# Mean, variance and broadcast of the conv's norm one attention step later, and the last router tile one step sooner, in the middle chunks of a streaming encoder layer

## The chip, the core and the metric

The kernel runs as one program on one core of a Trainium2 chip. The metric is the time of one execution on the device in microseconds (us), lower is better. The kernel before takes 1924.71 us, the median of 3 runs (1922.03 to 1924.83).

## What is computed

One layer over 2048 tokens of width 1024, in fp32:

```
proj = LN(x) @ w_in + b_in               # conv value | conv gate | q (8 heads) | k (2) | v (2)
conv = silu(LN_512(dwconv31(a * sigmoid(g))))      # LN over the 512 channels: mean, variance, scale
attn = softmax with sinks, sliding window of 2 chunks of 64 tokens
x    = LN(alpha*x + concat(conv, attn) @ w_out + b_out)
x    = LN(alpha*x + HierMoE(x))          # router: x @ [w_rg | w_re], top 1 of 4 groups, top 2 of 8 experts
```

## The kernel before

**Tiling.** The sequence is cut into 4 chunks of 512 tokens (`T = 512`, `NCH = 4`), each of 4 tiles of 128 tokens. The first 925 us or so are the trunk; after it come the routing tables, the 32 experts and the last norm, which the change does not touch.

**A period.** The work of a period `c` mixes three chunks: the attention of chunk `c` in 8 steps of 64 tokens, the input projections of chunk `c + 1` (`gate_tile`, `a_tile`, `q_tile`, `k_tile`, `v_tile`: 24 matmuls of 128x512 each, line 736, but for v, line 761), and the output projection (`out_half`, line 807), second norm (`ln2`) and router of chunk `c - 1`. Periods 1 and 2 are written by `middle_period`; periods 0 and 3 have functions of their own. There is no planner: each engine has its own function with its own order written out by hand, and the engines meet only at semaphores. A step on TensorE is `scores(c, a)`, then other work with `attend(c, a - 1)` in it, then `p_transposes(c, a)` (line 787), which needs the softmax of the step from VectorE and ScalarE.

**The conv and its norm.** VectorE does the depthwise conv as 124 taps (31 taps by 4 channel tiles, line 1696, the first of each channel tile on line 1693) that are spread over two periods; `conv_end` does the last of them. Channel index 0 leads: its first 12 taps follow one another, from the 13th on the taps of two channel tiles alternate. Then comes a chain over four engines for the norm: `conv_mean` on TensorE (8 matmuls, line 828), `conv_centre` on VectorE (line 1753), `square` on ScalarE (line 1303), `conv_variance` on TensorE (32 matmuls of one column, line 837), `conv_var` on VectorE (line 1758), a power on GpSimd, `conv_diag` on VectorE, `conv_broadcast` on TensorE (line 843), `crs_evac` on ScalarE, `conv_scale` on VectorE (line 1773) and `silu` on ScalarE (line 1312). Mean and variance use the PSUM bank `TP[0]`, the broadcast `TP[1]`.

**The router.** For each of 4 tiles: `x2_transposes` (line 815, into both `TP` banks), `x2T_evac` on ScalarE (line 1246), `router` on TensorE (line 822, into `TP[0]`), `logits_evac` on ScalarE (line 1251). So the norm's chain and the router's tiles take turns with the two `TP` banks.

**Weights.** The 14 column tiles of `w_in` (1 MB each) come again in each period through a ring of 4 buffers. SyncE issues them in order; the fifth load of a period, for `gate_tile(c + 1, 2)`, stands behind the stores of the last tile of `ln2` (`store_x2(c - 1, 3)`, lines 390 and 391).

Of the kernel before, what the change touches and what calls it, by code (L numbers as in the profile page):

```python
# [65 lines left out]
def build(nc, x, ln_in_g, ln_in_b, w_in, b_in, w_dw, ln_conv_g, ln_conv_b, sinks, w_out, b_out,  # L66
          ln_mix_g, ln_mix_b, w_rg, b_rg, w_re, b_re, w1, w3, w2, ln_ffn_g, ln_ffn_b, out):
    ctx = ExitStack()
    with ctx:
# [643 lines left out]
        def _(pe):  # L713
# [105 lines left out]
            def router(c, j):  # L819
                pe.wait_ge(S["x2T_ready"], 2 * (4 * c + j) + 2)  # L820
                for k in range(KD):
                    m = pe.matmul(TP[0][:, 0:NR], x2T[:, k, :], wr[:, k, :], start=(k == 0), stop=(k == KD - 1))  # L822
                m.then_inc(S["lg_done"], 1)

            def conv_mean(c):
                pe.wait_ge(S["conv_st"], CW * CT * (c + 1))
                for ct in range(CT):
                    m = pe.matmul(TP[0][:, :], cmean[:, :], mix[c % 2][:, ct, :], start=(ct == 0), stop=(ct == CT - 1))  # L828
                m.then_inc(S["mean_done"], 1)
# [76 lines left out]
            def middle_period(c):  # L906
                pe.wait_ge(S["mixc_ready"], 4 * c)
                pe.wait_ge(S["o_ready"], 8 * c)
                pe.wait_ge(S["qk_ready"], 5 * (c + 1))
                out_half(c - 1, 0)  # L910
                scores(c, 0)
                if c == 1:
                    pe.wait_ge(S["crs_ready"], c)
                else:
                    pe.wait_ge(S["lg_ready"], 4 * (c - 1))
                x_transposes(c + 1, 0)
                pe.wait_ge(S["v_ready"], c + 1)
                out_half(c - 1, 1)
                pe.wait_ge(S["xT_ready"], 8 * (c + 1) + 2)
                x_transposes(c + 1, 1)  # L920
                p_transposes(c, 0)

                scores(c, 1)
                out_half(c - 1, 2)
                attend(c, 0)
                pe.wait_ge(S["xT_ready"], 8 * (c + 1) + 4)
                x_transposes(c + 1, 2)
                out_half(c - 1, 3)
                p_transposes(c, 1)

                scores(c, 2)
                pe.wait_ge(S["xT_ready"], 8 * (c + 1) + 6)
                x_transposes(c + 1, 3)
                pe.wait_ge(S["o_evac"], 8 * (c - 1) + 1)
                out_half(c - 1, 4)
                attend(c, 1)
                pe.wait_ge(S["o_evac"], 8 * (c - 1) + 2)
                out_half(c - 1, 5)
                pe.wait_ge(S["xT_ready"], 8 * (c + 2))
                x2_transposes(c - 1, 0)  # L940
                p_transposes(c, 2)

                scores(c, 3)
                pe.wait_ge(S["o_evac"], 8 * (c - 1) + 3)
                out_half(c - 1, 6)
                router(c - 1, 0)
                attend(c, 2)
                pe.wait_ge(S["o_evac"], 8 * (c - 1) + 4)
                out_half(c - 1, 7)
                p_transposes(c, 3)  # L950

                scores(c, 4)
                pe.wait_ge(S["o_evac"], 8 * (c - 1) + 6)
                gate_tile(c + 1, 0)
                attend(c, 3)
                pe.wait_ge(S["o_evac"], 8 * c)
                gate_tile(c + 1, 1)
                pe.wait_ge(S["lg_ready"], 4 * (c - 1) + 1)
                x2_transposes(c - 1, 1)
                router(c - 1, 1)  # L960
                pe.wait_ge(S["lg_ready"], 4 * (c - 1) + 2)
                conv_mean(c)
                p_transposes(c, 4)

                scores(c, 5)
                a_tile(c + 1, 0)
                attend(c, 4)
                a_tile(c + 1, 1)
                conv_variance(c)
                pe.wait_ge(S["cv_sum"], c + 1)  # L970
                x2_transposes(c - 1, 2)
                router(c - 1, 2)
                p_transposes(c, 5)

                scores(c, 6)
                pe.wait_ge(S["u_ready"], 4 * (c + 1) + 1)
                gate_tile(c + 1, 2)
                attend(c, 5)
                pe.wait_ge(S["u_ready"], 4 * (c + 1) + 2)
                gate_tile(c + 1, 3)  # L980
                conv_broadcast(c)
                p_transposes(c, 6)

                scores(c, 7)
                a_tile(c + 1, 2)
                attend(c, 6)
                a_tile(c + 1, 3)
                pe.wait_ge(S["crs_ready"], c + 1)
                pe.wait_ge(S["lg_ready"], 4 * (c - 1) + 3)
                x2_transposes(c - 1, 3)  # L990
                router(c - 1, 3)
                p_transposes(c, 7)
                q_tile(c + 1, 0)
                attend(c, 7)
                for g in range(1, GQ):
                    q_tile(c + 1, g)
                k_tile(c + 1)
                v_tile(c + 1)

            def last_period(c):  # L1000
# [18 lines left out]
                pe.wait_ge(S["o_evac"], 8 * (c - 1) + 2)  # L1019
                out_half(c - 1, 5)  # L1020
                attend(c, 1)
                pe.wait_ge(S["lg_ready"], 4 * (c - 1))
                x2_transposes(c - 1, 0)
                router(c - 1, 0)
# [95 lines left out]
            for c in range(1, NCH - 1):  # L1120
                middle_period(c)
# [95 lines left out]
        def _(act):  # L1217
# [155 lines left out]
            def middle_period(c):  # L1373
# [27 lines left out]
                pT_evac(c, 4)  # L1401

                exps(c, 5)
                act.wait_ge(S["lg_done"], 4 * (c - 1) + 2)
                square(c, 0)
                square(c, 1)
                o_evac(c, 4)
                square(c, 2)
                square(c, 3)
                act.wait_ge(S["var_done"], 4 * (c + 1))  # L1410
                x2T_evac(c - 1, 2)
                logits_evac(c - 1, 2)
                pT_evac(c, 5)

                exps(c, 6)
                o_evac(c, 5)
                sigmoid(c + 1, 2)
                sigmoid(c + 1, 3)
                crs_evac(c)
                pT_evac(c, 6)  # L1420

                exps(c, 7)
                o_evac(c, 6)
                x2T_evac(c - 1, 3)
                logits_evac(c - 1, 3)
                pT_evac(c, 7)
                silu(c)
                q_evac(c + 1, 0)
# [189 lines left out]
        def _(dve):  # L1618
# [218 lines left out]
            def middle_period(c):  # L1837
# [36 lines left out]
                ln2(c - 1, 3)  # L1874

                softmax_max(c, 5)
                conv_centre(c)
                softmax_norm(c, 5)
                glu(c + 1, 0)
                conv_taps(c + 1, 0, 4)  # L1880
                glu(c + 1, 1)
                conv_taps(c + 1, 4, 8)
                conv_var(c)

                softmax_max(c, 6)
                conv_taps(c + 1, 8, 12)
                softmax_norm(c, 6)
                conv_diag(c)
                conv_taps(c + 1, 12, 26)

                softmax_max(c, 7)
                conv_scale(c)
                softmax_norm(c, 7)
                glu(c + 1, 2)
                conv_taps(c + 1, 26, 32)
                glu(c + 1, 3)
                conv_taps(c + 1, 32, 60)
                if c + 2 < NCH:
                    ln1(c + 2, 0)
                    ln1(c + 2, 1)  # L1900
# [338 lines left out]
```

## Time and profile before

| | |
|---|---|
| median of 3 runs | 1924.71 us (1922.03 to 1924.83) |
| the profiled execution, its own time | 1925.0 us |
| its span, first to last instruction | 1923.1 us |
| mean granted clock of TensorE | 0.923 |
| TensorE (PE) busy | 1658.4 us, 86% |
| VectorE (DVE) busy | 1323.8 us, 69% |
| ScalarE (ACT) busy | 798.0 us, 41% |
| GpSimd (POOL) busy | 376.5 us, 20% |

Times of rows count from the start of the span. The granted clock is 1.00 at full speed (2.4 GHz) and 0.50 at the lower level (1.2 GHz). PEld is TensorE's loading of weights, which runs beside PE. In brackets behind a row of a timeline stands the idle time of the engine before it and what ended it. Period 1 runs from about 320 to 531 us, period 2 from about 531 to 732 us.

### The profile page before, as it was taken

How to read it: one execution, taken by the hardware profiler on the slowest of the kernel's cores; microseconds unless marked ns; L12 is line 12 of the kernel's file. 1: busy time of each engine (PE TensorE's matmuls, PEld its weight loads, DVE VectorE, ACT ScalarE, POOL GpSimd, SP SyncE). 2: the span in 40 equal slices, each digit the busy share in tenths (PEclk: the TensorE clock that was granted, in tenths of full speed). 3: DMA queues.
4: the chain of work that ended last, by engine and by line, in shares of the span. 5: the costliest groups of instructions: out<-in, count | busy, mean ns of one | idle time of the engine just before them, and what ended most of it. 6: DMA issues, size and time to landing. Idle time of an engine off the chain costs nothing.

```text
span 1923.1 us, 23013 instructions
## 1 busy us (share of the span) xinstructions
PE 1658.4 (86%) x7569; PEld 1283.7 (67%) x7570; DVE 1323.8 (69%) x1780; ACT 798.0 (41%) x1374; POOL 376.5 (20%) x331
## 2 busy tenths in 40 slices
PE   1793799989998999889279999999999999999950
PEld 1682577568855885554168888888888887788840
DVE  3488978986779677533769754775474788474937
ACT  2323333422242321231067653564353677364736
POOL 3213002300330000000122321122121213122228
PEclk9996889998998899779589999999999999999975
DMA  6873325223421434112449795879585999678966
GB/s 199 268 250 142 120 89 196 101 107 107 154 102 69 150 121 153 66 44 77 153 141 367 258 310 176 282 246 306 174 282 161 365 371 375 191 260 285 363 192 263
DMA packets 145867, 386.46 MB, mean 201 GB/s; under 512 B 17486, under 2 KB 27887, under 8 KB 138638
## 3 DMA queue, kind: packets, MB, share of 16 engines
q1 hardware_dynamic: 131662, 334.31, 47.7%
q0 software_dynamic: 14144, 51.39, 11.2%
q8 instruction: 33, 0.54, 0.1%
q14 instruction: 28, 0.23, 0.0%
HBM read 312.27 MB, written 73.40 MB: 201 GB/s over the span
## 4 chain that ended last, share of the span: by engine, by line
PE 67%; DVE 16%; DMA 7%; issue 4%; POOL 4%; ACT 3%; SPq 1%; DVEq 0%; ACTq 0%; POOLq 0%
PE bank L736 13%; PE bank L1164 8%; PE bank L1166 8%; PE bank L1165 8%; DVE big L1696 7%; PE bank L807 6%; DMA arena<-in_w_dram 6%; PE bank L1179 4%; PE bank L1181 4%; PE bank L1180 4%; PE bank L1145 2%; PE bank L761 2%; PE bank L822 1%; PE bank L828 1%; POOL rf L709 1%
## 5 line engine op out<-in xcount | busy, mean ns | idle before, releaser
L1696 DVE SCALAR_TENSOR_TENSOR big<-big,cols 128x512 f32<-128x512 f32 x480 | 350.6, 789 | 3.1
L2137 DVE TENSOR_TENSOR rest<-arena,high 128x1024 fp32r<-128x1024 f32 x256 | 300.4, 1221 | 52.3 <-ACT high L1537 52.1
L1164 PE MATMUL bank<-high,xeh 128*128 128x512 f32 x768 | 305.9, 398 | 16.1 <-DVE xel L2129 16.1
L1166 PE MATMUL bank<-high,xel 128*128 128x512 f32 x768 | 301.1, 392 | 0.0
L1165 PE MATMUL bank<-rest,xeh 128*128 128x512 f32 x768 | 300.5, 391 | 0.0
L1537 ACT CAST high<-arena 128x1024 fp32r<-128x1024 f32 x256 | 253.5, 1052 | 76.9 <-DVE big L2116 38.0
L736 PE MATMUL bank<-xTh,ring 128*128 128x512 f32 x832 | 273.7, 405 | 5.1 <-DVE xTl L1641 5.1
L807 PE MATMUL bank<-arena,big 128*128 128x512 f32 x512 | 230.9, 605 | 1.6 <-ACT big L1312 1.6
L736 PEld LDWEIGHTS bank<-xTh,ring 128*128 128x128 f32 x832 | 162.0, 195 | 45.5 <-DVE xTl L1641 5.8
L1164 PEld LDWEIGHTS bank<-high,xeh 128*128 128x128 f32 x768 | 145.4, 189 | 46.9 <-issue 18.1
L807 PEld LDWEIGHTS bank<-arena,big 128*128 128x128 f32 x512 | 96.9, 194 | 115.6 <-issue 113.8
L736 PE MATMUL bank<-xTl,ring 128*128 128x512 f32 x416 | 166.2, 399 | 0.0
L1166 PEld LDWEIGHTS bank<-high,xel 128*128 128x128 f32 x768 | 145.0, 189 | 31.1
L1165 PEld LDWEIGHTS bank<-rest,xeh 128*128 128x128 f32 x768 | 145.6, 190 | 29.2
L580 POOL TENSOR_TENSOR rs<-ve,mhalf 128x1 f32<-128x1 f32 x32 | 33.1, 1034 | 652.9 <-DVE ve L1656 396.8
L1179 PE MATMUL bank<-high_w,heh 128*128 128x512 f32 x384 | 154.4, 402 | 3.3 <-DVE rest L2181 3.3
L2181 DVE TENSOR_TENSOR rest<-arena,high_w 128x1024 fp32r<-128x1024 f32 x128 | 148.2, 1221 | 7.8 <-ACT high_w L1580 7.8
L1181 PE MATMUL bank<-high_w,hel 128*128 128x512 f32 x384 | 150.7, 392 | 0.0
L1180 PE MATMUL bank<-rest,heh 128*128 128x512 f32 x384 | 150.5, 392 | 0.0
L1580 ACT CAST high_w<-arena 128x1024 fp32r<-128x1024 f32 x128 | 124.9, 1056 | 4.5 <-DMA arena<-in_w_dram 4.5
L2155 DVE TENSOR_TENSOR big<-big,bank 128x512 f32<-128x512 f32 x48 | 32.9, 685 | 124.6 <-PE bank L1166 124.6
L662 POOL DMA_INDIRECT big<-x_d,idx x48 | 49.9, 1039 | 312.4 <-PE bank L1145 307.0
(207 smaller groups left out, 2376.9 us busy)
## 6 DMA issues: line engine op xcount, KB each, us to landing
arena<-in_w_dram SPq DMA_DIRECT2D x96, 2048.0 KB, 14.8
ring<-wi_d SPq DMA_DIRECT2D x42, 1024.0 KB, 4.9
wi_d<-ring SPq DMA_DIRECT2D x14, 1024.0 KB, 5.9
big<-in_x_dram SPq DMA_DIRECT2D x16, 512.0 KB, 4.9
res_d<-big SPq DMA_DIRECT2D x16, 512.0 KB, 3.1
arena<-res_d SPq DMA_DIRECT2D x16, 512.0 KB, 5.6
x_d<-arena SPq DMA_DIRECT2D x16, 512.0 KB, 2.7
sum_d<-arena SPq DMA_DIRECT2D x16, 512.0 KB, 3.6
```

The costliest lines, as they stand in the source:

```text
L736: m = pe.matmul(dst, w[:, a, :], b_[:, k, :], start=(k == 0 and j == 0), stop=(k == KD - 1 and j == 2))
L807: m = pe.matmul(PR[i % 4][:, :], mt[:, k % CT, j * P:(j + 1) * P], wout[:, k, n * 512:(n + 1) * 512], start=(k == 0), stop=(k == KD - 1))
L1164: pe.matmul(dst[:, :], xeh[:, k, :], wh13[s][w][:, k, :], start=(k == 0), stop=False)
L1165: pe.matmul(dst[:, :], xeh[:, k, :], wl[s][w][:, k, :], start=False, stop=False)
L1166: m = pe.matmul(dst[:, :], xel[:, k, :], wh13[s][w][:, k, :], start=False, stop=(k == KD - 1))
L1179: pe.matmul(YB[n][:, :], heh[:, f, :], wh2[:, f, c0], start=(f == 0), stop=False)
L1180: pe.matmul(YB[n][:, :], heh[:, f, :], wl[s][2][:, f, c0], start=False, stop=False)
L1181: m = pe.matmul(YB[n][:, :], hel[:, f, :], wh2[:, f, c0], start=False, stop=(f == KE - 1))
L1537: act.copy(wh13[s][w][:, 2 * q:2 * q + 2, :], we[s][w][:, 2 * q:2 * q + 2, :])\
L1696: m = dve.scalar_tensor_tensor(mix[c % 2][:, ct, :], u[:, ct, k:k + T], w, mix[c % 2][:, ct, :], ALU.mult, ALU.add)
L2137: dve.tensor_tensor(wl[s][w][:, k2, :], we[s][w][:, k2, :], f32(wh13[s][w][:, k2, :]), ALU.subtract)\
L2181: dve.tensor_tensor(wl[s][2][:, q, :], we[s][2][:, q, :], f32(wh2[:, q, :]), ALU.subtract)\
```

## The change

In the middle periods alone, three orders are rewritten. On TensorE, `conv_mean` goes from the end of step 4 to the end of step 5, behind the third router tile (index 2) instead of ahead of it; `conv_variance` from step 5 to step 6, `conv_broadcast` from step 6 to step 7, and the fourth router tile (index 3) from step 7 to step 6, behind the variance. ScalarE's squares, `crs_evac`, `x2T_evac` and `logits_evac` follow, and so do VectorE's `conv_centre`, `conv_var`, `conv_diag` and `conv_scale`; the taps of the next chunk are cut up anew around them and stay the same in number and order. Two waits for `crs_ready` are placed anew, since the last router tile no longer waits for it.

```diff
@@ TensorE, middle_period
-                if c == 1:
-                    pe.wait_ge(S["crs_ready"], c)
-                else:
-                    pe.wait_ge(S["lg_ready"], 4 * (c - 1))
+                pe.wait_ge(S["crs_ready"], c)
+                pe.wait_ge(S["lg_ready"], 4 * (c - 1))
                 x_transposes(c + 1, 0)
...
                 x2_transposes(c - 1, 1)
                 router(c - 1, 1)
-                pe.wait_ge(S["lg_ready"], 4 * (c - 1) + 2)
-                conv_mean(c)
                 p_transposes(c, 4)
 
                 scores(c, 5)
                 a_tile(c + 1, 0)
                 attend(c, 4)
                 a_tile(c + 1, 1)
-                conv_variance(c)
-                pe.wait_ge(S["cv_sum"], c + 1)
+                pe.wait_ge(S["lg_ready"], 4 * (c - 1) + 2)
                 x2_transposes(c - 1, 2)
                 router(c - 1, 2)
+                pe.wait_ge(S["lg_ready"], 4 * (c - 1) + 3)
+                conv_mean(c)
                 p_transposes(c, 5)
 
                 scores(c, 6)
...
                 gate_tile(c + 1, 3)
-                conv_broadcast(c)
+                conv_variance(c)
+                pe.wait_ge(S["cv_sum"], c + 1)
+                x2_transposes(c - 1, 3)
+                router(c - 1, 3)
                 p_transposes(c, 6)
 
                 scores(c, 7)
                 a_tile(c + 1, 2)
                 attend(c, 6)
                 a_tile(c + 1, 3)
-                pe.wait_ge(S["crs_ready"], c + 1)
-                pe.wait_ge(S["lg_ready"], 4 * (c - 1) + 3)
-                x2_transposes(c - 1, 3)
-                router(c - 1, 3)
+                conv_broadcast(c)
                 p_transposes(c, 7)
@@ TensorE, last_period
                 attend(c, 1)
+                pe.wait_ge(S["crs_ready"], c)
                 pe.wait_ge(S["lg_ready"], 4 * (c - 1))
@@ ScalarE, middle_period
                 exps(c, 5)
-                act.wait_ge(S["lg_done"], 4 * (c - 1) + 2)
+                o_evac(c, 4)
+                x2T_evac(c - 1, 2)
+                logits_evac(c - 1, 2)
+                pT_evac(c, 5)
+
+                exps(c, 6)
                 square(c, 0)
                 square(c, 1)
-                o_evac(c, 4)
+                o_evac(c, 5)
+                sigmoid(c + 1, 2)
+                sigmoid(c + 1, 3)
                 square(c, 2)
                 square(c, 3)
                 act.wait_ge(S["var_done"], 4 * (c + 1))
-                x2T_evac(c - 1, 2)
-                logits_evac(c - 1, 2)
-                pT_evac(c, 5)
-
-                exps(c, 6)
-                o_evac(c, 5)
-                sigmoid(c + 1, 2)
-                sigmoid(c + 1, 3)
-                crs_evac(c)
+                x2T_evac(c - 1, 3)
+                logits_evac(c - 1, 3)
                 pT_evac(c, 6)
 
                 exps(c, 7)
                 o_evac(c, 6)
-                x2T_evac(c - 1, 3)
-                logits_evac(c - 1, 3)
+                crs_evac(c)
                 pT_evac(c, 7)
@@ VectorE, middle_period
                 softmax_max(c, 5)
-                conv_centre(c)
                 softmax_norm(c, 5)
                 glu(c + 1, 0)
                 conv_taps(c + 1, 0, 4)
                 glu(c + 1, 1)
-                conv_taps(c + 1, 4, 8)
+                conv_taps(c + 1, 4, 10)
+                conv_centre(c)
+
+                softmax_max(c, 6)
+                conv_taps(c + 1, 10, 14)
+                softmax_norm(c, 6)
+                conv_taps(c + 1, 14, 22)
                 conv_var(c)
 
-                softmax_max(c, 6)
-                conv_taps(c + 1, 8, 12)
-                softmax_norm(c, 6)
+                softmax_max(c, 7)
                 conv_diag(c)
-                conv_taps(c + 1, 12, 26)
-
-                softmax_max(c, 7)
-                conv_scale(c)
+                conv_taps(c + 1, 22, 24)
                 softmax_norm(c, 7)
                 glu(c + 1, 2)
-                conv_taps(c + 1, 26, 32)
+                conv_taps(c + 1, 24, 32)
                 glu(c + 1, 3)
-                conv_taps(c + 1, 32, 60)
+                conv_taps(c + 1, 32, 36)
+                conv_scale(c)
+                conv_taps(c + 1, 36, 60)
```

## Rows read from the trace of the kernel before

**Rows 1.** Busy us by stage: PE, PEld, DVE, ACT, POOL; PEclk; DMA share, GB/s.

```profile
320.00:531.00 211.00, 200.32 (x903) 142.12 (x903) 167.75 (x271) 61.75 (x167) 36.79 (x18) 0.94 0.36 131
531.00:732.00 201.00, 190.04 (x871) 135.11 (x871) 154.41 (x258) 61.91 (x168) 18.71 (x11) 0.94 0.31 114
```

**Rows 2.** Waits of TensorE, 320 to 930 us: total, times, longest.

```profile
PE bank L828 <- DVE big L1696: 16.1, 3, 5.7
```

**Rows 3.** Timeline of TensorE in period 1: start, us, operation, count.

```profile
409.24 1.98 PE L822 MATMUL bank<-wr,arena 128*128 128x36 f32 x16 [0.86 <-ACT arena L1246]
416.95 5.37 PE L828 MATMUL bank<-big,cmean 128*128 128x512 f32 x8 [5.74 <-DVE big L1696]
440.39 1.97 PE L815 MATMUL bank<-ident,arena 128*128 128x128 f32 x8 [0.27 <-DVE cve L1758]
465.10 0.60 PE L787 MATMUL bank<-ident,big 128*128 128x128 f32 x4
478.18 1.03 PE L815 MATMUL bank<-ident,arena 128*128 128x128 f32 x8
481.80 1.09 PE L787 MATMUL bank<-ident,big 128*128 128x128 f32 x4
522.61 7.08 PE L807 MATMUL bank<-arena,big 128*128 128x512 f32 x16
```

**Rows 4.** Timeline of TensorE in periods 0 and 2.

```profile
234.27 3.70 PE L828 MATMUL bank<-big,cmean 128*128 128x512 f32 x8 [2.45 <-DVE big L1696]
...
618.98 6.74 PE L828 MATMUL bank<-big,cmean 128*128 128x512 f32 x8 [5.74 <-DVE big L1696]
```

**Rows 5.** Timeline of VectorE in period 1.

```profile
405.95 10.86 DVE L1696 SCALAR_TENSOR_TENSOR big<-big,cols 128x512 f32<-128x512 f32 x14
420.51 1.28 DVE L1661 SCALAR_TENSOR_TENSOR arena<-arena,rs,big 128x1024 f32<-128x1024 f32 x1 [0.51 <-POOL rs L580]
423.69 0.69 DVE L1723 TENSOR_REDUCE mx<-bank 128x4 f32<-128x512 f32 x1 [1.89 <-PE bank L775]
467.71 2.49 DVE L1773 TENSOR_TENSOR big<-big 128x512 f32<-128x512 f32 x4
478.43 0.75 DVE L1668 SCALAR_TENSOR_TENSOR big<-bank,cols,big 128x512 f32<-128x512 f32 x1 [1.53 <-issue]
522.81 0.69 DVE L1712 TENSOR_TENSOR big<-bank,bv_b 128x512 f32<-128x512 f32 x1 [5.29 <-PE bank L761]
```

**Rows 6.** Granted clock (PEclk) of stretches in periods 1 and 2, columns as in rows 1.

```profile
413.00:417.00 4.00, 0.05 (x1) 0.08 (x1) 3.82 (x7) 0.00 (x0) 0.00 (x0) 0.57 0.00 0
437.50:454.00 16.50, 15.56 (x65) 14.39 (x65) 5.36 (x12) 3.84 (x14) 1.01 (x1) 0.50 0.12 49
482.00:485.00 3.00, 3.00 (x10) 2.51 (x10) 3.00 (x5) 2.23 (x4) 0.00 (x0) 0.50 0.13 49
642.00:656.00 14.00, 12.83 (x54) 11.76 (x54) 3.46 (x10) 3.43 (x13) 1.01 (x1) 0.51 0.07 29
680.00:686.00 6.00, 5.22 (x38) 4.58 (x37) 5.61 (x9) 2.81 (x5) 0.00 (x0) 1.00 0.50 178
```

**Rows 7.** Chain of work that ended last, in order of time, in period 1.

```profile
465.70 0.89 PE bank L775 x8
466.60 5.48 PE bank L736 x24
482.89 6.63 PE bank L736 x24
```

**Rows 8.** SyncE's ring loads of line 425, issues from 421 to 434 us.

```profile
L425 SPq DMA_DIRECT2D ring<-wi_d x3: 320/779/1194, 422.7 to 429.2; - x3
...
DMA to landing us min/median/max: 7.5/7.7/9.2
```

**Rows 9.** Timeline of ScalarE in period 1.

```profile
426.40 0.21 ACT L1286 ACTIVATE es<-sk 128x4 f32<-128x4 f32 x1
459.17 1.28 ACT L1258 ACT_TABLE_LOAD   x1
```

More of the change, by code:

```diff
@@ L1403, in middle_period @@
                 exps(c, 5)
-                act.wait_ge(S["lg_done"], 4 * (c - 1) + 2)
-                square(c, 0)
-                square(c, 1)
                 o_evac(c, 4)
-                square(c, 2)
-                square(c, 3)
-                act.wait_ge(S["var_done"], 4 * (c + 1))
                 x2T_evac(c - 1, 2)
@@ L1415, in middle_period @@
                 exps(c, 6)
+                square(c, 0)
+                square(c, 1)
                 o_evac(c, 5)
@@ L1418, in middle_period @@
                 sigmoid(c + 1, 3)
-                crs_evac(c)
+                square(c, 2)
+                square(c, 3)
+                act.wait_ge(S["var_done"], 4 * (c + 1))
+                x2T_evac(c - 1, 3)
+                logits_evac(c - 1, 3)
                 pT_evac(c, 6)
```

## The prediction

> **What bounds the kernel now.** I read the busy time by stage first. In the two middle periods TensorE is busy for 200 of 211 us and 190 of 201 us, VectorE for 168 and 154 us [rows 1]. So in these stages the time is TensorE's work, the speed at which it is clocked, and its few waits; VectorE has some 45 us to spare in each. The view of TensorE's waits says which waits these are. The longest is that of the conv's mean (line 828) for VectorE's last taps (line 1696): 16.1 us in three places, 5.7 us at most [rows 2]. The timelines put one of 5.74 us into period 1 and one of 5.74 us into period 2 [rows 3, 4]; the rest is in period 3, whose order stays. The cause is in VectorE's timeline: the last 14 taps run until 416.8 us without a gap [rows 5], while TensorE ended the second router tile at 411.2 us [rows 3] and stands in order before the mean.
>
> Then I read the granted clock. It falls to one half while TensorE waits (0.57 from 413 to 417 us) [rows 6], and the mean that follows runs its 8 matmuls in 5.37 and 6.74 us in periods 1 and 2, where the same 8 take 3.70 us in period 0 at full clock [rows 3, 4]. It is at one half again from the variance until into the next projection tile: 16.5 us in period 1 and 14 us in period 2 [rows 6]. What TensorE does there is short work, the 32 one-column matmuls, 8 transposes, 16 router matmuls of 36 columns, 4 transposes and the scores, for which it is nearly always busy (15.6 of 16.5 us). A third place is the last router tile of period 1 (478 to 482 us), behind which the clock is 0.50 for 3 us; at the same place of period 2 it stays at 1.00 [rows 6].
>
> **The change, part by part.** Since TensorE is the path, I price what its own queue no longer waits for, and then ask of each other engine whether it is in time at the new places.
>
> (1) The wait before the mean. The taps end at 416.8 us. In the new order TensorE goes from 411.2 us into p_transposes(4), scores(5), a projection tile, attend and a second tile. The same five stand, at full clock, between p_transposes(6) at 465.10 and the router's transposes at 478.18 us [rows 3]: 13.1 us. Then comes the third router tile, 3.6 us (478.18 to 481.80) [rows 3], and only then the mean, at 427.9 us even if nothing of this is slowed. That is 11 us after the last tap, so the wait is gone: 5.74 us in each of two periods.
>
> (2) The mean at full clock. It then follows dense work and a router tile. I take 3.70 us for it: 1.67 us less in period 1, 3.04 us less in period 2.
>
> (3) A new wait ahead of the mean, for the copy of the logits of the third tile, since both use one bank. The nearest wait of this kind, for VectorE's small sum before line 815, is 0.27 us [rows 3], the one for the larger x2T copy 0.86 us [rows 3]. The copy is of 36 columns and so nearest to the first: I take 0.4 us, between 0.3 and 0.9. It can't be a gain.
>
> (4) The last router tile leaves the end of step 7, where it was followed by 3 us at half clock in period 1. The next projection tile takes 6.63 us there against 5.48 [rows 7], the four transposes 1.09 us against 0.60 [rows 3]. So 1.6 us less in period 1, nothing in period 2, where the clock held. The tile's own 3.6 us are not saved: they go behind the variance.
>
> (5) The stretch of short work behind the variance stays: variance, transposes, router, p_transposes. Only the scores behind it change from those of step 6 to those of step 7. The latter are 8 matmuls of 128 columns with 0.89 us at full clock [rows 7], 1.8 at half; the former are 16 of 64 columns, by that row at most 1.8 us at full clock and 3.6 at half. They change places with the two levels: at most 3.6 + 0.9 becomes 1.8 + 1.8, which is 0.9 us less. Since a matmul of half the columns is shorter I take 0.6 us less in each period, between 0 and 0.9.
>
> (6) New short stretches. Step 4 now runs the second router tile, p_transposes and scores without a pause (the router part alone is 1.98 us from 409.24 on [rows 3]), and step 5 ends in a router tile, the mean, p_transposes and scores. The rows have the like of it twice, at the end of step 7: once the clock fell (the loss of 1.6 us in part 4), once it held [rows 6]. Two such places in each period at even odds give 1.6 us more per period, between 0 and 3.2.
>
> The Trainium skill ("TensorE: Matmul & The Clock Gate", section "A second HAM failure mode: psum-queue depth-cycling") says that short idles between groups of matmuls that cycle through PSUM banks can make the clock swing between its two levels, and this speaks against packing router tiles, mean and scores closer together. By it both places would fall in both periods, and the total below would be 3.2 us smaller. The trace bears it out half: one fall at two such places [rows 6].
>
> Sum for period 1: 5.74 + 1.67 - 0.4 + 1.6 + 0.6 - 1.6 = 7.6 us. For period 2: 5.74 + 3.04 - 0.4 + 0 + 0.6 - 1.6 = 7.4 us. Together 15.0 us.
>
> **Who must be in time.** VectorE has ln2 of the last tile done at 421.8 us [rows 5], then come the maxima and exponentials of step 5. They take 2.9 us now, from 423.69 to 426.6 [rows 5, 9], so ScalarE has them behind it at 424.7. TensorE's transposes of the third router tile begin at 411.2 + 13.1 = 424.3 and their first bank is full half a us later [rows 3], so ScalarE is free just then. Lateness here costs itself, some tenths. Behind it VectorE does the norm (1.3), two glu of 0.75, ten taps of 0.78 (10.86 by 14) and the centring, of the same shape as the scaling with 2.49 [rows 5]: until about 437.8. The variance is due 11.8 us (two tiles and an attend, 466.4 to 478.2 [rows 3, 7]) behind gate_tile(2) at 434.1, thus at 445.9 us, so the centring and the squares have 8 us of cover. The two squares of the second half stand behind the sigmoids. The last sigmoid takes 0.7 us after gate_tile(3), while the first two columns of the variance keep TensorE busy, so I count nothing; a square that needed a table load of its own would cost 1.28 us [rows 9] in each period. Whether the sigmoid's table serves squares too, the trace does not show, since today squares stand behind exponentials alone; no load between these two stands in the timeline, and so I take 0 of the 0 to 1.28 us.
>
> The scale, diagonal and silu come about 11 us later than now. VectorE must still be ready for v: from the last glu to the end of its queue it needs 39.1 us (478.43 to 522.81 less 5.29 of idle), and now 2.49 us of scaling more [rows 5], 41.6 us. TensorE from the end of that a_tile to the end of v: 44.4 us now (478.18 to 522.61) [rows 3], less 3.6 for the router tile and 1.6 of clock, plus 0.9 for the broadcast (2 matmuls of the mean's shape, of which 8 take 3.70 [rows 4]): 40.1 us. So v's copies start about 1.5 us late. They aren't needed until out_half(0), scores and the first transposes are through, 7.08 us and some 3 more [rows 3], and they take 2 us themselves: 5 us of cover are left. In period 2 VectorE does no ln1 there and has more. The two added waits on `crs_ready` are for a copy that ends 50 us earlier.
>
> SyncE's queue is the closest call. Its fifth ring load stands behind the stores of ln2's last tile and goes out at 422.7 us, whatever TensorE does; the three loads from there on take 7.5 to 9.2 us to land, so this first one is there by 431.9 at the latest [rows 8]. gate_tile(2) wants it at 411.2 + 13.1 + 3.6 + 0.4 + 3.7 for the mean + 0.4 and 1.7 for p_transposes and scores = 434.1 us. The cover is 2.2 us at least, and holds.
>
> **The rivals.**
> A. Forecast: 15.0 us less, for the wait and the clock around it. Chance 0.64.
> B. The clock takes back a good part: both new short stretches fall in both periods (3.2 us more lost), or the long one grows from 14 to 16.5 us in period 2 (1.25 us). That leaves 10.5 to 12 us: 1913 to 1914.5. For it: three of the clock's falls in period 1. Against it: 1.00 at 680 to 686 us [rows 6]. Chance 0.18.
> C. Neither new stretch falls: 15.0 + 3.2 = 18.2 us less, and up to 20 with the long stretch of period 1 at period 2's length: 1905 to 1906.5. Chance 0.11.
> D. The weights of gate_tile(2) come late. The three ring loads and 1 MB of stores now go out bunched together, as the a tiles that free the ring's buffers end some 11 us earlier. Each us beyond 434.1 costs one, in two periods. At landing times of 7.5 to 9.2 us [rows 8] it costs nothing; at 11.4 us it begins, at 18.9 the whole gain is gone, and at 21 us the kernel is 4.2 us slower: 1929. Nothing in rows 8 points there. Chance 0.02 for slower, 0.05 for a part of the gain lost in this or another wait (1915 to 1922).
>
> **How the numbers follow.** The sum is made against the profiled execution, 1925.0 us (span 1923.1 and 1.9 around it), 0.3 above the median of 1924.71. Less 15.0 us this is 1910.0, against the median 1909.7; I say 1910. The range takes in B's and C's ends with half a us or two for what a shift does to the clock's falls in periods and experts behind: 1904 to 1918. About 0.2%, 3.8 us, is what a measurement of this kernel can tell from no change. All of A to C are beyond it: faster 0.94, same 0.03, slower 0.03.
>
> **What would show it.** Right: in the view of TensorE's waits, line 828 has one long wait left (period 3); line 828 takes about 3.7 us in periods 1 and 2; VectorE's idle time before the maxima moves from step 6 to step 7; periods 1 and 2 are 7 to 8 us shorter each and nothing else moves. Wrong: a wait of line 736 for a transfer at gate_tile(2), half clock between 411 and 435 us of period 1 for more than 3.4 us, a long wait of the squares or of line 815 in step 6, or TensorE waiting for v's copies.

## The result

The changed kernel takes 1903.32 us, the median of 4 runs (1899.47 to 1904.37), against 1924.54 us before (4 runs). The ratio is 0.9889, 95% interval 0.9872 to 0.9906: 21.2 us faster. That is just below the range of the forecast (1904 to 1918, 1910 named): the sign was right, the size was not. The profiled execution is the fastest of the four, 1899.5 us with a span of 1897.8 us, 25.3 us shorter than the span of before. In five later executions of the two kernels (below) the difference in the trunk's two middle periods came out again, so the size is no accident of this one.

The waits of TensorE from 320 to 910 us in the profile after (in total, times, longest). Lines of ScalarE and VectorE are 2 and 3 lower than in the kernel before; the lines of TensorE's helpers are the same. Line 1126 is the first matmul of the routing tables, behind the trunk.

```profile
PE bank L822 <- ACT arena L1244: 13.0, 14, 3.0
PE bank L1126 <- DVE big L2057: 10.8, 1, 10.8
PE bank L828 <- DVE big L1693: 4.6, 1, 4.6
```

Of the 16.1 us in three waits of [rows 2] one is left, the one of period 3. The timeline of TensorE in period 1 after:

```profile
409.86 1.98 PE L822 MATMUL bank<-wr,arena 128*128 128x36 f32 x16 [0.87 <-ACT arena L1244]
424.76 1.03 PE L815 MATMUL bank<-ident,arena 128*128 128x128 f32 x8
426.57 1.98 PE L822 MATMUL bank<-wr,arena 128*128 128x36 f32 x16 [0.78 <-ACT arena L1244]
428.83 3.70 PE L828 MATMUL bank<-big,cmean 128*128 128x512 f32 x8 [0.28 <-ACT logits L1249]
446.32 3.67 PE L837 MATMUL bank<-cmean,arena 128*128 128x1 f32 x32
450.26 1.94 PE L815 MATMUL bank<-ident,arena 128*128 128x128 f32 x8 [0.27 <-DVE cve L1755]
452.87 3.63 PE L822 MATMUL bank<-wr,arena 128*128 128x36 f32 x16 [0.67 <-ACT arena L1244]
457.20 1.91 PE L775 MATMUL bank<-big 128*128 128x128 f32 x8
471.40 1.02 PE L843 MATMUL bank<-big,ones 128*128 128x512 f32 x2
```

The mean waits 0.28 us, for the logits, and takes 3.70 us, against a wait of 5.74 and a length of 5.37 us in [rows 3]. TensorE comes to it at 428.6 us, the forecast had 427.9. From the start of this second router tile (409.86 us, 409.24 before) to the end of v's matmuls and the start of the next out_half (511.42, 522.61 before) period 1 is 11.8 us shorter, where 7.6 was forecast.

The granted clock in the profile after, with columns as in rows 1:

```profile
411.00:446.00 35.00, 33.94 (x175) 26.46 (x175) 31.50 (x56) 10.64 (x31) 1.52 (x1) 1.00 0.47 181
450.00:461.00 11.00, 10.07 (x42) 9.25 (x43) 2.13 (x8) 3.75 (x8) 1.02 (x1) 0.53 0.06 24
461.00:482.00 21.00, 21.00 (x95) 15.92 (x95) 18.61 (x30) 8.07 (x19) 0.00 (x0) 1.00 0.42 144
641.00:649.00 8.00, 7.20 (x37) 6.86 (x36) 0.44 (x1) 2.26 (x5) 0.72 (x1) 0.57 0.00 0
```

Here is what the forecast did not have. It let the stretch at half clock behind the variance stay as it was (16.5 and 14 us in [rows 6]; 17.1 and 13.6 us by the measure below) and put one new fall into each period ahead of it. In the profile after, the clock is full from 411 to 446 us, and the stretch behind the variance is 10.2 us in period 1 and 6.8 us in period 2. (These and all such lengths below are twice the sum of 1 less the granted clock over slices of 1 us.)

### The profile page after: what moved, and what is told of

Its sections match the earlier page's. It is cut to its first block, busy times and chain, and to the rows that moved or that the text cites. A ratio compares the mean times of both kernels' runs of the same rounds, so it can differ in the third digit from the quotient of the medians.

```text
span 1897.8 us, 23013 instructions
## 1 busy us (share of the span) xinstructions
PE 1642.9 (87%) x7569; PEld 1272.5 (67%) x7570; DVE 1327.4 (70%) x1780; ACT 797.5 (42%) x1374; POOL 370.0 (19%) x331
## 4 chain that ended last, share of the span: by engine, by line
PE 68%; DVE 15%; DMA 7%; POOL 3%; issue 3%; ACT 3%; SPq 1%; DVEq 0%; ACTq 0%; POOLq 0%
PE bank L736 12%; PE bank L1162 8%; PE bank L1164 8%; PE bank L1163 8%; PE bank L807 8%; DVE big L1693 7%; DMA arena<-in_w_dram 6%; PE bank L1177 4%; PE bank L1179 4%; PE bank L1178 4%; PE bank L1143 2%; PE bank L761 2%; PE bank L822 2%; POOL rf L709 1%; PE bank L828 1%
## 5 line engine op out<-in xcount | busy, mean ns | idle before, releaser
L1693 DVE SCALAR_TENSOR_TENSOR big<-big,cols 128x512 f32<-128x512 f32 x480 | 355.1, 795 | 3.2
L736 PE MATMUL bank<-xTh,ring 128*128 128x512 f32 x832 | 268.9, 398 | 5.1 <-DVE xTl L1638 5.1
```

The lines of the kernel that those rows point to most:

```text
L736: m = pe.matmul(dst, w[:, a, :], b_[:, k, :], start=(k == 0 and j == 0), stop=(k == KD - 1 and j == 2))
L1693: m = dve.scalar_tensor_tensor(mix[c % 2][:, ct, :], u[:, ct, k:k + T], w, mix[c % 2][:, ct, :], ALU.mult, ALU.add)
```

## The experiments

Two theories of the surplus. Theory 1: the new order itself keeps the clock up, since it bundles TensorE's short work (router tiles, variance, transposes, scores) otherwise between the dense tiles, as the projection tiles of 24 matmuls of 512 columns are called here. Theory 2: the order gives the wait and little more, and the clock's falls were short by luck in this execution. Each run stands with its ratio to the kernel before, which ran beside it on the same chip.

**1. The changed kernel again.**

> The changed kernel once more, unchanged, for its ratio and for how much the clock's stretches vary. Theory 1 (the half-clock stretch behind the variance is shorter because of the new order): ratio 0.988 to 0.990, and the profile shows again about 10 us at half clock in period 1 and 7 us in period 2 behind the variance, none between 411 and 446 us. Theory 2 (the changed kernel's stretches are short by luck of where the clock's changes fell): they come out longer by several us in this execution, up to the 16.5 and 14 us of before, and the span is up to 7 us longer than 1897.8 us.

1900.88 us, ratio 0.9874 (0.9859 to 0.9890). Behind the variance 13.6 us in period 1 and 6.8 us in period 2, and one short fall of 3.4 us at 430 us. So the gain holds. That one of the new short stretches can fall was not expected of theory 1; it was to show none between 411 and 446 us.

**2. The wait alone.** In the kernel before, the last 14 taps of periods 1 and 2 on 32 of 512 columns, so that the rest of their sum is left out. VectorE is then early with what stands behind them too, so the edit moves a little more than the wait:

```diff
-                conv_end(c, 110)
+                conv_end(c, 110, 32)      # these taps on columns 0:32 of 512
```

> The kernel before, its order untouched, with the last 14 taps of periods 1 and 2 on 32 of 512 columns (the rest of these taps' sum is left out), so that VectorE is done before TensorE asks for the mean. The wait alone. Both theories: line 828 without its 5.74 us and at 3.7 us in both periods, which is 7.4 and 8.8 us or 16 us of the change's gain. Theory 1: the stretch behind the variance stays at 14 to 16.5 us, ratio 0.991 to 0.993. Theory 2: it can be short as well, down to 0.988.

1915.39 us, ratio 0.9947 (0.9932 to 0.9961): 8.8 us by the medians, 9.8 us between the spans, 10.9 us at the end of the trunk (the first matmul of the routing tables starts at 922.6 us, 933.5 before). Expected were about 16 (7.4 and 8.8), a ratio of 0.991 to 0.993: a miss. The timeline and the clock of TensorE tell why:

```profile
411.68 5.40 PE L828 MATMUL bank<-big,cmean 128*128 128x512 f32 x8 [0.28 <-ACT logits L1251]
```

```profile
412.00:416.00 4.00, 4.00 (x6) 1.54 (x5) 2.48 (x3) 0.00 (x0) 1.52 (x1) 0.57 0.04 16
432.00:450.00 18.00, 17.04 (x71) 15.43 (x72) 7.25 (x17) 4.11 (x14) 1.02 (x1) 0.53 0.13 51
```

The wait went (0.28 us are left of 5.74), and the mean still ran at half clock in period 1, behind the router tile. In period 2 it ran at full clock. The stretch behind the variance was 17.1 us in both periods, and the end of step 7 fell for 3.4 us in both. In all 44.4 us lie below full clock; before there were 51.1, of which 7.6 lay inside the two waits and so 43.5 in TensorE's work. So in this execution of the old order the wait is worth 5.5 us in each period, and the clock gives nothing back.

**3. The last router tile back in step 7.** The changed kernel with one part undone (the two copies of ScalarE for this tile go back with it):

```diff
 # step 6
                 conv_variance(c)
-                pe.wait_ge(S["cv_sum"], c + 1)
-                x2_transposes(c - 1, 3)
-                router(c - 1, 3)
                 p_transposes(c, 6)
 # step 7
                 conv_broadcast(c)
+                pe.wait_ge(S["cv_sum"], c + 1)
+                pe.wait_ge(S["crs_ready"], c + 1)
+                x2_transposes(c - 1, 3)
+                router(c - 1, 3)
                 p_transposes(c, 7)
```

> The changed kernel with one part undone: the last router tile is back in step 7, behind the broadcast. Theory 1 in the form that the length of unbroken short work behind the variance sets the loss: that stretch loses 3.6 us of work (7 us at half clock), is at half clock for 3 to 5 us less, but a new short stretch at the end of step 7 costs 0 to 2 us, so within 3 us per period of the changed kernel, ratio 0.986 to 0.990. If instead the router's place is a cause of the gain by itself: 0.990 to 0.992.

1901.49 us, ratio 0.9878 (0.9864 to 0.9893), by its time not to be told from the changed kernel. The clock does what theory 1 says, and more. It doesn't fall behind the variance in either period, where only p_transposes and scores follow and the next dense tile comes 4.8 us after the variance's start; it falls for 3.4 us at the end of step 7 in both. Period 1:

```profile
446.00:470.00 24.00, 22.50 (x132) 18.56 (x131) 18.73 (x35) 8.23 (x20) 1.02 (x1) 0.98 0.37 132
470.00:472.50 2.50, 2.50 (x7) 1.97 (x6) 2.50 (x4) 2.48 (x3) 0.00 (x0) 0.50 0.00 0
```

So 6.8 us lie below full clock in the two periods, where the changed kernel has 17.0 to 23.8, and the two periods together are 3.0 us or more shorter than in any of its four executions (table under 9 to 12). Of the 5.1 us that the clock gives (half of 17.0 less 6.8), a new wait of 0.72 us behind the broadcast takes 1.4 us. In the kernel's time it doesn't show: what comes behind the two periods lasts 1200.6 us here and 1194.4 to 1201.5 us in the executions of the changed kernel, whose order there is the same.

**4. The variance one projection tile sooner.**

```diff
+                conv_variance(c)
                 pe.wait_ge(S["u_ready"], 4 * (c + 1) + 2)
                 gate_tile(c + 1, 3)
-                conv_variance(c)
                 pe.wait_ge(S["cv_sum"], c + 1)
                 x2_transposes(c - 1, 3)
```

> The changed kernel with the variance one projection tile sooner, ahead of gate_tile(3) instead of behind it, so that 5.7 us of dense work lie between the variance and the router tile. Theory 1: the clock does not fall or falls for 3 us at most in each period, which gives back 2 to 4 us per period: ratio 0.984 to 0.987. Theory 2: no difference from the changed kernel beyond noise, 0.988 to 0.990.

1906.01 us, ratio 0.9901 (0.9887 to 0.9915): a miss, some 5 us slower than run 1, the changed kernel beside it. The variance now waits for its squares,

```profile
442.70 1.95 PE L837 MATMUL bank<-cmean,arena 128*128 128x1 f32 x16
445.76 2.43 PE L837 MATMUL bank<-cmean,arena 128*128 128x1 f32 x16 [1.11 <-ACT arena L1301]
```

which is 2.6 us in the two periods, and the clock falls behind it and again behind the router tile: 6.8 and 3.4 us, with 3.4 us at 429 us, in period 1, 6.8 and 3.4 us in period 2. That is 23.8 us in all, as in run 1: several short falls in place of a long one are no gain. The dense tile between the variance and the router tile, from which theory 1 expected 2 to 4 us per period, didn't keep the clock up: it fell for 6.8 us behind the variance with 5.4 us from the variance's start to that tile, its wait included.

**5. The last router tile alone, in the kernel before.**

```diff
                 gate_tile(c + 1, 3)
+                pe.wait_ge(S["lg_ready"], 4 * (c - 1) + 3)
+                x2_transposes(c - 1, 3)
+                router(c - 1, 3)
                 conv_broadcast(c)
...
                 a_tile(c + 1, 3)
-                pe.wait_ge(S["crs_ready"], c + 1)
-                pe.wait_ge(S["lg_ready"], 4 * (c - 1) + 3)
-                x2_transposes(c - 1, 3)
-                router(c - 1, 3)
                 p_transposes(c, 7)
```

> The kernel before with the last router tile alone moved, from the end of step 7 to step 6, ahead of the broadcast; the wait for the mean stays. Theory 1 (what counts is how short work is bundled): the end of step 7 no longer goes to half clock (3.4 us in most periods seen so far), step 6 may instead; the stretch behind the variance stays at 13.6 to 17 us: ratio 0.998 to 1.000. Rival (the router tile's move is what gave the surplus): 0.994 or less.

1925.32 us, ratio 1.0008 (0.9999 to 1.0017). No gain: the tile taken from the end of step 7 brings nothing by itself. It stands ahead of the broadcast here, and not behind the variance as in the changed kernel. The end of step 7 no longer falls, but the new place does once, for 3.4 us at 669 us, and with 13.6 and 17.1 us behind the variance the time below full clock is 51.1 us, as before.

**6. The changed kernel with the old kind of scores behind the router tile.**

```diff
                 p_transposes(c, 6)
-                scores(c, 7)
+                scores(c, 7, True)        # 16 matmuls of 64 columns, same result
```

> The changed kernel with the scores of step 7, which stand behind the variance and the router tile, as 16 matmuls of 64 columns in place of 8 of 128 (same result), as the scores of step 6 that stood there before. Theory 1a (the kind and number of the short matmuls behind the router tile decide how long the clock stays low): the stretch behind the variance grows back from 7 to 14 us at half clock to 14 to 17 us, ratio 0.990 to 0.992. Theory 1b (it is the dense work ahead of and the position of the variance): less than 1 us per period more, 0.988 to 0.989.

1902.78 us (1901.25 to 1911.02), ratio 0.9895 (0.9875 to 0.9915). By time this is inconclusive: the interval overlaps that of the changed kernel. The profiled execution, the slowest of the five with 1911.02 us, looks like theory 1a: 17.1 and 13.7 us behind the variance, and 3.4 us ahead of it in period 2.

```profile
448.00:466.00 18.00, 17.06 (x75) 15.80 (x75) 3.70 (x13) 5.92 (x16) 1.02 (x1) 0.53 0.14 55
646.00:661.00 15.00, 14.06 (x58) 12.60 (x58) 4.34 (x12) 4.83 (x14) 1.02 (x1) 0.54 0.04 18
```

But three of its five executions took 1901.25 to 1902.78 us at a granted clock of 0.930 to 0.933 over the whole execution, which are times and clocks of the changed kernel; only the two of 1908.98 and 1911.02 us have 0.928. So the old scores can bring the long stretch back, and do not in every execution.

**7. The kernel before with 8 wide matmuls for the scores behind the router tile** (the keys come in another order than the values, so the attention of these steps is another).

```diff
-                scores(c, 6)
+                scores(c, 6, True)        # 8 matmuls of 128 columns
```

> The kernel before with the scores of step 6 in the middle periods as 8 matmuls of 128 columns in place of 16 of 64 (the keys come in the other order than the values, so the attention of these steps is another). Theory 1a: the stretch behind the variance shrinks from 17.1 and 13.6 us to 10 us or less in both periods, ratio 0.994 to 0.997. Theory 1b: the saving is that of the matmuls, 1 to 2 us per period at half clock, ratio 0.998 to 0.999.

1917.79 us, ratio 0.9966 (0.9954 to 0.9978): some 6 us faster, within theory 1a's range, but the clock's stretch is 13.7 and 13.6 us, not 10 or less. Theory 1a in its strong form fell: the stretches add up to 3.4 us less than before, not to the changed kernel's. Of the 10.2 us less below full clock in this execution (40.9 against 51.1), the other 6.8 lie at the mean of period 2 and at the end of step 7; the same edit needn't have caused them.

**8. A version made from this.** Order of run 3, but the last router tile ahead of the broadcast, and the transposes of router tiles 1 to 3 one projection tile ahead of the router's matmuls (first cut against the changed kernel, second against run 3; ScalarE's copies follow):

```diff
-                a_tile(c + 1, 1)
                 pe.wait_ge(S["lg_ready"], 4 * (c - 1) + 2)
                 x2_transposes(c - 1, 2)
+                a_tile(c + 1, 1)
                 router(c - 1, 2)
...
                 attend(c, 6)
+                pe.wait_ge(S["cv_sum"], c + 1)
+                x2_transposes(c - 1, 3)
                 a_tile(c + 1, 3)
+                router(c - 1, 3)
                 conv_broadcast(c)
-                pe.wait_ge(S["cv_sum"], c + 1)
-                pe.wait_ge(S["crs_ready"], c + 1)
-                x2_transposes(c - 1, 3)
-                router(c - 1, 3)
```

> A version made from what the runs so far say. Order of the changed kernel, but the last router tile in step 7 ahead of the broadcast, and for router tiles 1 to 3 the transposes one projection tile ahead of the router's matmuls, so that TensorE doesn't wait for the copy between them (0.8 us, three times per period) and no two pieces of short work follow one another. Theory 1: hardly any half clock in the two periods, 5 us or more less than the changed kernel, ratio 0.982 to 0.986. Theory 2 (the clock's falls are where they are by chance): 0.986 to 0.988 for the three waits alone.

1896.14 us (1891.55 to 1898.34), ratio 0.9860 (0.9843 to 0.9877): the lowest median of all, 27 us below that of the kernel before. Its interval still overlaps those of the changed kernel (0.9872 to 0.9906, and 0.9859 to 0.9890 in run 1), and the ratio is the end of theory 1's range and of theory 2's alike, so the time doesn't part them. The clock does: one fall of 3.4 us in period 1 and two in period 2, 10.2 us in all against 17.0 to 23.8. Period 1:

```profile
411.00:449.00 38.00, 35.91 (x192) 28.29 (x191) 32.27 (x57) 11.71 (x32) 1.52 (x1) 1.00 0.50 192
449.00:453.00 4.00, 4.00 (x18) 3.52 (x17) 2.08 (x7) 2.52 (x6) 1.01 (x1) 0.57 0.06 25
453.00:500.00 47.00, 47.00 (x244) 38.70 (x243) 41.97 (x63) 12.76 (x27) 6.32 (x5) 1.00 0.39 141
```

The two periods are 5.8 us shorter than in the first profile of the changed kernel, 3.4 by the clock and most of the rest by waits. Of the six waits of 0.8 to 0.9 us between a router tile's transposes and its matmuls four are gone. The two of the third tile (index 2) grew, as its copy comes late:

```profile
425.33 1.98 PE L822 MATMUL bank<-wr,arena 128*128 128x36 f32 x16 [1.81 <-ACT arena L1244]
```

**9 to 12. Chance or order.** Two more executions of each kernel, for the clock.

> The kernel before, unchanged, for the clock alone: how long the stretch at half clock behind the variance is in another execution. Theory 1: 13.6 or 17.1 us in both periods, whatever the execution, since the orders with 16 small matmuls of scores behind the router tile have shown nothing shorter. Theory 2 (chance): 7 to 10 us can come up too.

> As the run ahead of it, one more execution. Theory 1: 13.6 or 17.1 us in both periods. Theory 2: 7 to 10 us can come up.

> The changed kernel, unchanged, for the clock alone. Theory 1: 6.8 to 13.6 us behind the variance in each period, 0 or 3.4 us at the two new stretches of short work, and less half clock in the two periods together than in any execution of the kernel before. Theory 2: 17 us can come up.

> As the run ahead of it, one more execution. Theory 1: 6.8 to 13.6 us behind the variance in each period. Theory 2: 17 us can come up.

They took 1927.11 and 1922.87 us (before), 1902.81 and 1903.68 us (changed). With the two first profiles and run 1, the time below full clock in us:

```
execution                behind the variance     periods 1 and 2
                         period 1   period 2     in all
before                     17.1       13.6         51.1
before, run 9              13.7       17.1         51.2
before, run 10             17.1       13.6         51.1
changed                    10.2        6.8         17.0
changed, run 1             13.6        6.8         23.8
changed, run 11             6.8       10.2         17.0
changed, run 12             6.8       10.2         17.0
```

The stretch behind the variance in period 1 has its row for the kernel before in [rows 6]; here it is in run 9 (the kernel before) and in run 12 (the changed one):

```profile
439.00:453.00 14.00, 12.77 (x56) 11.85 (x57) 3.46 (x10) 2.70 (x9) 1.02 (x1) 0.51 0.09 38
```

```profile
451.00:460.00 9.00, 8.20 (x40) 7.62 (x38) 1.52 (x5) 3.40 (x7) 0.48 (x1) 0.62 0.00 0
```

The two kernels share no value in the last column, and behind the variance the ranges (13.6 to 17.1 and 6.8 to 13.6) only touch. Theory 2 fell. Within the changed order chance moves a single stretch by up to 7 us. The clock over whole executions agrees: it is 0.930 to 0.934 in all ten of the changed kernel, and 0.922 to 0.926 in all of the kernel before that ran beside runs 1 to 12.

How long the two middle periods take together parts the orders more finely than the kernel's time. It is counted from the first out_half of period 1 to that of period 3, in us, one execution each; beside it stands the time below full clock:

```
before                       402.4    51.1
before, runs 9 and 10        402.0    51.2      402.3    51.1
changed                      378.9    17.0
changed, runs 1, 11 and 12   382.1    23.8      379.3    17.0      379.2    17.0
run 2, the wait alone        391.5    44.4
run 3, router tile back      376.0     6.8
run 4, variance sooner       385.4    23.8
run 5, router tile alone     402.3    51.1
run 6, old scores            388.4    34.2
run 7, wide scores           395.8    40.9
run 8, apart                 373.1    10.2
```

## Why the prediction was wrong

The wait before the mean, its cause and the new waits were as forecast; the failure is in two of the clock's terms, parts 5 and 6 of the sum. Part 5 counted 0.6 us per period where 3.4 came, part 6 took off 1.6 us where nothing fell. Period by period, for the profiled executions (forecast, then measured):

```
part                                  period 1         period 2
1 the wait before the mean            5.74    5.74     5.74    5.74
3 the new wait for the logits        -0.4    -0.28    -0.4    -0.28
2, 4, 5, 6 the clock, together        2.3     6.8      2.0     6.5
together                              7.6    12.3      7.4    12.0
measured shift                               11.8             11.6
```

The parts add up to 24.3 us, 0.9 more than the shifts; that is left open. The measured clock row is half of the time below full clock that went while TensorE was at work: period 1 had 27.3 us, 3.6 of them inside the idle wait, and has 10.2 us; period 2 had 23.8 us, 4 of them inside the wait, and has 6.8. The measured shifts are those of the start of the next out_half, 522.61 to 511.42 and 722.97 to 700.14 us; to the first 0.6 us are added, by which the second router tile of period 1 began later (409.24 to 409.86), and from the second the first shift is taken off.

**Part 5** said that the stretch behind the variance stays, and took 0.6 us off for the scores. It shrank from 17.1 and 13.6 to 10.2 and 6.8 us, which is 3.4 us of time in each period. The step that failed is the view of this stretch as a fixed body of short work that is at half clock whatever stands around it. In the traces the clock falls 2.2 to 3.6 us after the variance begins in the old order and 2.2 to 5.5 us in the new; it is back 2.1 to 3.9 us, or 0 to 2.3 us, after the next dense tile began. The next dense tile itself comes 14.4 to 15.4 us after the variance begins in the old order and 11.7 to 13.7 us in the new. So the short work ends sooner and mostly begins to be slowed later. With 4.8 us of short work in a row (run 3) the clock did not fall there at all. Runs 6 and 7 speak for a part of the scores in this, but not more: put back, they went with 17.1 and 13.7 us in the one execution profiled, and three others had the times of the changed kernel; taken out of the old order they left 13.7 and 13.6 us. Why the fall mostly comes later after the variance's start in the new order stays open, and with it what makes up the rest.

**Part 6** charged one new fall of 1.6 us to each period, from even odds read off two places. Seen over four executions of the changed kernel it came once in sixteen places. The place that I took for its like, at the end of step 7, fell three times in six periods over three executions of the kernel before, so the even odds were right for it and did not carry over to the others. Why not, stays open: the new places hold no less short work. Rival B, which rested on such falls, did not come, and rival C was nearest (18.2 to 20 us less in all), but it too kept the long stretch. The rule of the Trainium skill weighed in the prediction ("TensorE: Matmul & The Clock Gate", section "A second HAM failure mode: psum-queue depth-cycling") would have had the clock swing at these places: no trace of the changed kernel agrees but run 1, at 430 us.

**Part 2** came out to the number (3.70 us in both periods), for a reason that was half wrong: I put the mean's half clock down to the wait. Run 2 took the wait away and the mean stayed at 5.40 us in period 1 (in period 2 the clock held), as it did in run 4 behind a wait of 0.28 us, so the router tile right ahead of it can be enough. **Part 4**: the fall behind the last router tile's old place is gone, 1.7 us in period 1 and nothing in period 2, as read. But the move is no gain by itself: ahead of the broadcast in the old order (run 5) it gave nothing, and undone in the new one (run 3) it left the two periods 3.0 us shorter, since its new place lengthens the stretch behind the variance. **Parts 1 and 3** held to 0.1 us.

**In time, or not.** Between VectorE's ln2 and the third router tile there was nothing to spare, as forecast to some tenths: the chain of work that ended last in the profile after stays on VectorE from 400 us to the maxima of step 5, but for small steps, and then runs through the exponentials and the copy behind them. TensorE's wait for this copy, 0.78 us, is no longer than at the same place of the other tiles.

```profile
422.41 0.61 DVE mx L1720
423.52 1.51 ACT big L1281 x8
425.13 0.26 ACT big L1292
425.45 1.08 ACT arena L1244 x2
426.57 1.99 PE bank L822 x16
```

VectorE's taps and ln2 are thus level with TensorE there, and VectorE would be the first to bound this place if more came off TensorE. The weights for gate_tile(2) were issued at 423.3 and landed 7.5 us later, 3.7 us ahead of the tile's start at 434.5: rival D's cover was 3.7 us, where at least 2.2 were forecast. The loads behind it took up to 12.4 us, more than the 7.5 to 9.2 us of [rows 8], and TensorE waited for none of them. The table of the sigmoid served the squares too, with no load between them:

```profile
446.52 0.69 ACT L1256 ACTIVATE big<-bank,cols 128x512 f32<-128x512 f32 x1 [2.92 <-PE bank L736]
447.36 0.63 ACT L1301 ACTIVATE arena<-big 128x512 f32<-128x512 f32 x1 [0.16 <-PE bank L837]
```

VectorE was ready for v 5.9 us after v's matmuls ended, where 1.5 us was forecast (5 us of cover were claimed; 7.08 and 3 us less the 2 us of the copies and these 1.5 are 6.6):

```profile
501.67 15.69 DVE L1693 SCALAR_TENSOR_TENSOR big<-big,cols 128x512 f32<-128x512 f32 x14
517.28 0.68 DVE L1709 TENSOR_TENSOR big<-bank,bv_b 128x512 f32<-128x512 f32 x1
```

No wait of TensorE came of it, but of the cover 1.7 us is left (517.28 + 2.0 against the need at 520.95). Another 1.7 us of the difference fell in period 3, whose order is the same: from its first out_half to the first matmul of the routing tables it lasts 210.5 us before and 208.8 us after, and over the four executions of the changed kernel 208.8 to 210.4. So it is not claimed for the change.

## What to carry to other kernels

Where TensorE bounds a stage, list the stretches of short matmuls with the granted clock beside them, and weigh how long such work stands in a row until the next dense tile, not its idle time alone: here the waits gave 11 us of the 23.4 us measured in two periods and the clock the rest. The length is no sure sign, as places of 4 to 5.4 us fell in some executions and kernels and held in others. So give such a term a range as wide as its whole stretch, and compare several executions, by the length of the changed stage, before a surplus is put down to the order. A dense tile between the transposes and the small matmuls that need their copies went with the fewest falls and the shortest periods but for the two waits that it made longer (run 8); don't cut short work at the price of a wait (run 4).

## What the runs showed of the hardware

The last 14 taps ahead of v's copies took 11.51 us in the profile before and 15.69 us in the profile after. GpSimd's products and sums of 128x1024 from SBUF ran beside them. The summary of these 14 taps, first before, then after (duration in ns: least, median, most):

```profile
L1696 DVE SCALAR_TENSOR_TENSOR big<-big,cols x14: 739/746/2885, 506.0 to 516.8; 128x512 f32<-128x512 f32 x14
```

```profile
L1693 DVE SCALAR_TENSOR_TENSOR big<-big,cols x14: 737/739/2858, 501.7 to 516.6; 128x512 f32<-128x512 f32 x14
```

Before, one tap lasted 2.88 us (at 506.02), after, three did (at 501.67, 507.10 and 509.87), each as GpSimd had started first; twice 2.1 us is the difference of 4.2 us. Before, GpSimd's second pair met VectorE the other way round, and it was GpSimd that waited:

```profile
512.76 6.99 POOL L587 TENSOR_TENSOR big<-big 128x1024 f32<-128x1024 f32 x1 [4.41 <-DMA res_d<-big]
```

```profile
507.00 2.40 POOL L587 TENSOR_TENSOR big<-big 128x1024 f32<-128x1024 f32 x1 [3.03 <-DMA res_d<-big]
```

The Trainium skill ("SBUF — State Buffer", section "Who interferes with whom") has it that a VectorE instruction with two inputs from SBUF and a GpSimd instruction that reads SBUF exclude each other for a whole instruction, and that the one issued first wins. The single taps agree. GpSimd's 6.99 us does not: by the rule it would have waited for the one tap under way, and it ended 2.2 us behind the last of them, which is about its own 2.4 us, so taps issued after it went ahead of it too. A shift of 11 us thus changed which engine waited, with no dependence between them.
